# An encoder layer on one core: attention values in groups of eight units in place of four, and no weight splits on Pool

## The chip, the cores and the metric

The kernel runs on one core of one Trainium2 chip. The metric is device time in microseconds (us), the median over several executions. A profile of one execution goes with it. Engines are named PE (TensorE, with PEld for its weight loads), DVE (VectorE), ACT (ScalarE), POOL (GpSimd) and SP (SyncE, which here only issues DMAs).

## The reference, cut to what matters

One encoder layer in float32: 2048 tokens, model width 1024. A joint input projection feeds two head groups, whose outputs are normalised, put side by side, projected and added to the residual; a SwiGLU FFN and a last RMSNorm follow.

```python
h = rmsnorm(x, g_norm_mix[l])
proj = h @ w_in[l]                       # 8 + 8 + 8 near heads, 8 window heads with 2 key/value heads
oa = neighbourhood_attention(qa, ka, va, na_rpb[l])   # window of 8 x 16 grid neighbours, bias by relative position
ob = windowed_gqa_sink(qb, kb, vb, swa_sink[l])       # |q - k| <= 128, one sink logit per head
o = concatenate([rmsnorm(oa, g_out_na[l]), rmsnorm(ob, g_out_swa[l])], axis=-1)
x = x + o @ w_out[l]
h = rmsnorm(x, g_norm_ffn[l])
x = x + (silu(h @ w_gate[l]) * (h @ w_up[l])) @ w_down[l]
```

In both kinds of attention p = softmax(q k + mask or bias) and o = p v, for each head of 64 columns.

## The kernel before, in words

The program has four phases on the same engines, ordered by semaphores alone: projection (`project_phase`), attention (`attention_phase`), output projection (`mix_phase`) and FFN (`feed_phase`). Products of full precision are made as three products of two-part operands: each weight and activation is split into a high part (a cast) and a low part (the rest). In the profile, PE's products have the line of the statement that issues them.

**Projection, its start.** SP loads `w_in` in slices of 512 KB into four slots (`load_w`), after the first x tile has arrived. The first four slices are the first panel's weights, two of its eight k-steps each. For slices 1 and 2 ACT makes the high part (`split_hi`) and DVE the low part (`split_lo`). For slices 0 and 3 (`BY_POOL`) Pool makes both, by a cast (L346) and a subtract (L348), with semaphores of their own. After them Pool issues three small DMAs for gains and then stores values. ACT and DVE also normalise and split the x tiles (`root`, `turn_hi`, `normed_tile`, `turn_lo`), which PE transposes (`turn_tile`, L552). PE's first product of `token_step` (L584) waits for the low part of slice 0, and each later pair of k-steps for its slice.

**Attention, its units and rounds.** A unit is one tile of 128 queries of one head; two heads go together, so units 2t and 2t+1 are the two heads (e = 0, 1) of tile t. A round is 16 tiles of two heads, 32 units. Rounds 0 to 3 are near attention, rounds 4 to 7 window attention. A near tile has three chunks of 128 keys in the first and last band of four tiles, and four chunks in the two bands between; a window tile has three, at both ends two.

A unit passes through these stages:
- score (PE, L1016 and L1017): two products of the unit's width into one of four banks of PSUM.
- shift (DVE, L963): adds bias or mask, writes the negated scores to one of eight buffers, and takes the minimum.
- exp (ACT, L915), with the sum.
- invert (DVE, L969) and normalise (DVE, L976), two steps behind.
- turn (PE, L1028): a transpose for each chunk, into one of two banks (`tp`).
- copy_turned (ACT, L937): copies the bank to `att_probs_turned` in SBUF.
- values (PE, L1050): for each chunk and head one product with 64 weight columns, so the engine works as 128x64 tiles here (128*64 in the rows) and as 128x128 in score and turn.
- results (DVE, L990): copies the values of four tiles (eight units) out; SP stores them.

**The order on each engine** is written out by `stream`: at step s every engine goes through its list of stages, each for unit s minus the stage's lag. PE's list is score (lag 0), turn (`TURN_LAG`), values (`PV_LAG`). ACT's is copy_turned (`TURN_LAG`), set_sinks (1), exp (0). DVE's is invert (2), shift (0), normalise (2), results (`OUT_LAG` = `PV_LAG` + 1). Steps run on across rounds. Within a step an engine issues in this order and waits in this order.

**The waits around the change.** `turn` waits for the normalised unit and for the copy that frees its bank:

```python
pe.wait_ge(probs_done, UNITS * r + u + 1)
pe.wait_ge(pt_copied, UNITS * r + u + 1)     # pt_copied starts at 2: the copy of unit u-2
```

`copy_turned` waits for the transposes of its unit and, through `pv_done`, for the values that last read the buffer it writes. There are eight buffers for turned units, in two SBUF tensors of four. `values` does nothing except at every fourth unit, where it takes the last four units (two tiles). It waits for the last copy, for the loads of values, and at a band's first tile for the results of two bands ago. `pv_done` counts tiles and starts at `PT_BUFS // 2`; SP's load of the next round's values, DVE's results and Pool's loads for the output projection wait for it. In near rounds Pool makes the bias tables beside all this (L893, 18 instructions in a round). At the end of the last round, PE's first product of the output projection stands behind the last turn and ahead of the last values.

Of the kernel before, what the change touches and what calls it, by code (L numbers as in the profile page):

```python
# [26 lines left out]
ALU = mybir.AluOpType  # L27
# [4 lines left out]
P = 128  # L32
BANK = 512
# [7 lines left out]
NT = S // P  # L41
# [18 lines left out]
def project_phase(nc, x, g_mix, w_in, rpb, cos2, sin2, ident_in, zeros_in, qk_dram, v_near_dram, v_win_dram,  # L60
# [5 lines left out]
    def sem(name):  # L66
        return nc.alloc_semaphore(name)
# [19 lines left out]
    w_hi_done, w_lo_done = sem("w_hi_done"), sem("w_lo_done")  # L87
    w_hi_by_pool, w_lo_by_pool = sem("w_hi_by_pool"), sem("w_lo_by_pool")
    proj_done, panel_read = sem("proj_done"), sem("panel_read")
# [11 lines left out]

    BY_POOL = (0, 3)
    slices = [(p, slice(2 * i, 2 * i + 2), slice(0, BANK)) for p in (2, 0) for i in range(4)]
# [26 lines left out]
    def wait_low(eng, n):  # L130

        if n in BY_POOL:
            eng.wait_ge(w_lo_by_pool, BY_POOL.index(n) + 1)
        else:
            eng.wait_ge(w_lo_done, n + 1 - sum(i < n for i in BY_POOL))

# [206 lines left out]
    def gpsimd():  # L343
        for i, n in enumerate(BY_POOL):
            pool.wait_ge(w_arrived[n], 16)
            nc.gpsimd.tensor_copy(w_part(0, n), raw_of(n)).then_inc(w_hi_by_pool, 1)  # L346
            pool.wait_ge(w_hi_by_pool, i + 1)
            nc.gpsimd.tensor_tensor(w_part(1, n), raw_of(n), w_part(0, n), ALU.subtract) \  # L348
                .then_inc(w_lo_by_pool, 1)
        with nc.allow_non_contiguous_dma(reason="gains, one for each partition"):  # L350
# [51 lines left out]
    def scalar():  # L402
# [11 lines left out]
        load_x(3)  # L414
        split_hi(1)
        split_hi(2)
        turn_hi(1)
        load_x(4)
        root(2, stage_spare)
        for t in range(NT):  # L420
# [3 lines left out]
            n = t + AHEAD  # L424
# [51 lines left out]
    def split_lo(n):  # L476
        dve.wait_ge(w_hi_done, n + 1 - sum(i < n for i in BY_POOL))
        nc.vector.tensor_tensor(w_part(1, n), raw_of(n), w_part(0, n), ALU.subtract) \
            .then_inc(w_lo_done, 1)
# [24 lines left out]
    def vector():  # L504
# [5 lines left out]
        turn_lo(0)  # L510
        split_lo(1)
        split_lo(2)
        turn_lo(1)
# [170 lines left out]
def attention_phase(nc, qk_dram, v_near_dram, v_win_dram, rel_dram, near_mask_in, win_mask_in, sink_in, ident_in, o_dram, mem,  # L684
# [4 lines left out]
    ROUNDS, NEAR_ROUNDS, UNITS = 8, 4, 2 * NT  # L689
    TURN_LAG, PV_LAG, NORM_LAG = 5, 7, 2  # L690
    OUT_LAG = PV_LAG + 1


    SC_BUFS, SN_BUFS, PT_BANKS, PT_BUFS, O_BANKS = 4, 8, 2, 8, 2
    W = 3 * P + 2
# [76 lines left out]
    def turned_buffer(u):  # L772

        i, half = u % PT_BUFS, PT_BUFS // 2
        return pt[i // half][:, i % half]

# [41 lines left out]
    def advance(kind, r):  # L818

        load_keys = kind.near or isinstance(r, int)  # L820
        for b in range(4):
            sp.wait_ge(scored, UNITS * r + 8 * (b + 1))
            load_q(kind, r + 1, b)
            if load_keys:
                load_k(kind, r + 1, b)
                sp.wait_ge(pv_done, PT_BUFS // 2 + NT * r + 4 * (b + 1))
                load_v(kind, r + 1, b)
            store(r, b)
# [67 lines left out]
    def gpsimd(proj):  # L896
        make_bias(0, proj)
        with pool.Fori(1, NEAR_ROUNDS) as r:
            make_bias(r)


        proj.out_weights_stored(pool)
        for k in range(KT):

            pool.wait_ge(shifted, UNITS * (NEAR_ROUNDS + 1) + 12 * k)
            if k == 0:
                pool.wait_ge(pv_done, PT_BUFS // 2 + NT * NEAR_ROUNDS)
            pool.dma_start(f32(w_pool[:, k::KT, :]), out_dram[k]).then_inc(out_weights_in, 16)
# [24 lines left out]
    def copy_turned(kind, r, u):  # L933
        n = kind.chunks(u // 2) * P
        act.wait_ge(p_turned, SN_BUFS + UNITS * r + u + 1)
        act.wait_ge(pv_done, PT_BUFS // 2 + NT * r + u // 2 - 3)
        nc.scalar.copy(turned_buffer(u)[:, 0:n], tp[:, u % 2, 0:n]).then_inc(pt_copied, 1)  # L937
# [41 lines left out]
    def results(kind, r, u):  # L979
# [3 lines left out]
        b = u // 8  # L983
        dve.wait_ge(pv_done, PT_BUFS // 2 + NT * r + 4 * (b + 1))
        dve.wait_ge(o_stored[b % 2], 16 * (2 * r + b // 2 + 1))
# [46 lines left out]
    def values(proj, kind, r, u):  # L1032
        if u % 4 != 3:
            return
        tiles = (u // 2 - 1, u // 2)
        for t in tiles:
            for i in kind.new_portions(t):
                pe.wait_ge(v_in[i], 16 * (r + 1) if kind.near else 16 * (NEAR_ROUNDS + 1))
        if kind.near and u == 3 and isinstance(r, int) and r == 0:
            proj.last_turn_read(pe)  # L1040
        pe.wait_ge(pt_copied, PT_BANKS + UNITS * r + u + 1)
        if tiles[0] % 4 == 0:
            pe.wait_ge(o_copied, 4 * r + u // 8 + 1)
        for t in tiles:
# [10 lines left out]
    def tensor(proj, mix):  # L1055
        pe.sem_inc(p_turned, SN_BUFS)
        pe.sem_inc(pt_copied, PT_BANKS)
        pe.sem_inc(pv_done, PT_BUFS // 2)
        stream(pe, [(0, partial(score, proj)), (TURN_LAG, partial(turn, proj)), (PV_LAG, partial(values, proj))],
# [9 lines left out]
class Memory:  # L1069
# [11 lines left out]
    def __init__(self, nc):  # L1081
# [11 lines left out]
        self.pr = self.at("att_probs", 147456, [P, 8, BANK])  # L1093
        self.pt = [self.at(f"att_probs_turned{i}", off, [P, 4, BANK]) for i, off in enumerate((163840, 177856))]
        self.o_st = self.at("att_o_stage", 172032, [P, 2, BANK])
# [1165 lines left out]
```

## Time and profile before

| | |
|---|---|
| time, median of 3 | 2223.06 us (2222.23 to 2223.48) |
| profiled execution | 2222.28 us, its span 2220.4 us |
| granted clock of PE, mean | 0.998 |
| PE busy | 2188.0 us (99%) |
| DVE busy | 1430.0 us (64%) |
| ACT busy | 930.0 us (42%) |
| Pool busy | 243.3 us (11%) |
| DMA | 393.46 MB, mean 177 GB/s |

The span is what the profiler saw from the first to the last instruction; the execution's time has 1.9 us around it. Busy time counts matmuls whose ends are modelled, and neighbours overlap, so a busy PE is not PE at its peak. Attention reaches from about 432 to 757 us of the span.

### The profile page before, as it was taken

The page shows a single profiled execution, that of the slowest core. Times are in us where ns is not written, and L with a number is a line of the kernel's source. Part 1 is how long each engine was busy: PE and PEld are TensorE (multiplying, and loading weights), DVE is VectorE, ACT ScalarE, POOL GpSimd, SP SyncE. Part 2 cuts the span into 40 slices and gives each one's busy share as a digit, 9 for nine tenths or more (in the row PEclk, how much of TensorE's full clock was granted, in tenths as well). Part 3 has the DMA queues.
Part 4 walks back from the last instruction along what each step waited for, and adds up shares of the span by engine and source line. Part 5 has one row for each costly group of instructions (what it writes and reads, how often), then busy time and mean ns, then how long its engine had stood idle before and what let it go on. Part 6 is the DMA issues. An engine that isn't in the chain of part 4 may idle for free.

```text
span 2220.4 us, 33179 instructions
## 1 busy us (share of the span) xinstructions
PE 2188.0 (99%) x11464; PEld 1814.7 (82%) x11464; DVE 1430.0 (64%) x2765; ACT 930.0 (42%) x1832; POOL 243.3 (11%) x267
## 2 busy tenths in 40 slices
PE   7999999999999999999999999999999999999998
PEld 6888888788888888888888888888888887888887
DVE  4423142499888778776656667765656578575676
ACT  4423121388888633353333335333333334131343
POOL 3370001145100000001121111100000000000000
PEclk9999999999999999999999999999999999999999
DMA  7488425789974376665454558433232286353544
GB/s 229 143 242 275 147 87 154 201 220 252 216 211 143 110 228 217 229 208 190 155 200 166 194 175 293 157 112 102 87 127 81 101 320 226 114 179 103 192 147 154
DMA packets 278149, 393.46 MB, mean 177 GB/s; under 512 B 15530, under 2 KB 182578, under 8 KB 271616
## 3 DMA queue, kind: packets, MB, share of 16 engines
q1 hardware_dynamic: 269040, 366.73, 51.9%
q0 software_dynamic: 6528, 16.07, 2.3%
q10 hardware_dynamic: 2448, 8.91, 1.4%
q8 instruction: 81, 1.33, 0.2%
q14 instruction: 52, 0.43, 0.1%
HBM read 246.16 MB, written 148.70 MB: 178 GB/s over the span
## 4 chain that ended last, share of the span: by engine, by line
PE 93%; DVE 3%; DMA 2%; issue 1%; ACT 1%; POOL 0%; DVEq 0%; ACTq 0%
PE late_psum L2088 12%; PE late_psum L2090 12%; PE late_psum L2089 12%; PE late_psum L2114 6%; PE late_psum L2115 6%; PE late_psum L2116 6%; PE late_psum L1050 4%; PE late_psum L1028 4%; PE late_psum L1432 3%; PE late_psum L584 3%; PE late_psum L586 3%; PE late_psum L585 3%; PE late_psum L1434 3%; PE late_psum L1433 3%; PE late_psum L611 3%; PE late_psum L613 3%
## 5 line engine op out<-in xcount | busy, mean ns | idle before, releaser
L2088 PE MATMUL late_psum<-ff_h,ff_ring 128*128 128x512 f32 x1232 | 479.6, 389 | 1.4 <-DVE ff_acts L1949 1.4
L2090 PE MATMUL late_psum<-ff_h,ff_ring 128*128 128x512 f32 x1232 | 479.3, 389 | 0.0
L2089 PE MATMUL late_psum<-ff_h,ff_ring 128*128 128x512 f32 x1232 | 479.3, 389 | 0.0
L2088 PEld LDWEIGHTS late_psum<-ff_h,ff_ring 128*128 128x128 f32 x1232 | 231.2, 188 | 50.1 <-DVE ff_acts L1949 2.3
L2090 PEld LDWEIGHTS late_psum<-ff_h,ff_ring 128*128 128x128 f32 x1232 | 231.2, 188 | 48.2
L2089 PEld LDWEIGHTS late_psum<-ff_h,ff_ring 128*128 128x128 f32 x1232 | 231.2, 188 | 48.1
L2114 PE MATMUL late_psum<-ff_d,ff_a 128*128 128x512 f32 x616 | 240.0, 390 | 2.1 <-DVE ff_x L2007 1.4
L2116 PE MATMUL late_psum<-ff_d,ff_a 128*128 128x512 f32 x616 | 239.7, 389 | 0.0
L2115 PE MATMUL late_psum<-ff_d,ff_a 128*128 128x512 f32 x616 | 239.7, 389 | 0.0
L2007 DVE TENSOR_TENSOR ff_x<-late_psum,ff_x 128x512 f32<-128x512 f32 x224 | 153.4, 690 | 118.4 <-PE late_psum L2116 117.8
L1907 DVE TENSOR_TENSOR ff_ring<-ff_raw,ff_ring 128x512 fp32r<-128x512 f32 x176 | 130.2, 741 | 104.6 <-ACT ff_ring L1784 104.4
L915 ACT ACTIVATE att_probs<-att_neg_scores,att_negmax 128x385 f32<-128x385 f32 (+3 forms) x256 | 163.7, 639 | 22.0 <-DVE att_negmax L963 20.6
L1799 ACT CAST ff_a<-ff_a 128x768 fp32r<-128x768 f32 (+2 forms) x96 | 81.4, 877 | 206.1 <-DMA ff_a<-acts_scratch 206.0
L1784 ACT CAST ff_ring<-ff_raw 128x512 fp32r<-128x512 f32 x176 | 109.3, 623 | 136.9 <-PE late_psum L2090 135.6
L1907 DVE TENSOR_TENSOR ff_ring<-ff_sums,ff_ring 128x512 fp32r<-128x512 f32 x132 | 94.1, 714 | 112.2 <-ACT ff_ring L1784 111.9
L1028 PE MATMUL late_psum<-ident,att_probs 128*128 128x128 f32 x816 | 133.7, 277 | 10.0 <-ACT att_probs_turned L937 3.8
L2114 PEld LDWEIGHTS late_psum<-ff_d,ff_a 128*128 128x128 f32 x616 | 115.6, 188 | 27.7 <-issue 2.1
L2116 PEld LDWEIGHTS late_psum<-ff_d,ff_a 128*128 128x128 f32 x616 | 115.6, 188 | 24.2
L2115 PEld LDWEIGHTS late_psum<-ff_d,ff_a 128*128 128x128 f32 x616 | 115.7, 188 | 23.6
L1028 PEld LDWEIGHTS late_psum<-ident,att_probs 128*128 128x128 f32 x816 | 100.4, 141 | 40.5 <-issue 16.4
L937 ACT COPY att_probs_turned<-late_psum 128x384 f32<-128x384 f32 (+2 forms) x256 | 124.4, 487 | 18.8 <-PE late_psum L1028 18.5
L976 DVE TENSOR_SCALAR att_probs<-att_probs,att_rtotal 128x384 f32<-128x384 f32 (+2 forms) x256 | 129.7, 507 | 0.1
(153 smaller groups left out, 3947.8 us busy)
## 6 DMA issues: line engine op xcount, KB each, us to landing
acts_scratch<-ff_acts SPq DMA_DIRECT2D x22, 1792.0 KB, 7.6
ff_a<-acts_scratch SPq DMA_DIRECT2D x24, 960.0 KB, 5.1
ff_raw<-in_w_gate SPq DMA_DIRECT2D x44, 512.0 KB, 3.8
ff_raw<-in_w_up SPq DMA_DIRECT2D x44, 512.0 KB, 4.0
ff_d<-down_scratch SPq DMA_DIRECT2D x21, 768.0 KB, 6.5
att_q_stack<-qk_scratch SPq DMA_DIRECT2D x56, 256.0 KB, 5.9
ffn_in_scratch<-mix_h_stage SPq DMA_DIRECT2D x8, 1792.0 KB, 6.2
ff_h<-ffn_in_scratch SPq DMA_DIRECT2D x14, 1024.0 KB, 8.6
```

The costliest lines, as they stand in the source:

```text
L915: nc.scalar.activation(pr[:, i, lo:hi], sn[:, i, lo:hi], ACT.Exp, bias=negmax[:, i:i + 1], scale=-1.0, accum_out=total[:, i:i + 1]).then_i ...
L937: nc.scalar.copy(turned_buffer(u)[:, 0:n], tp[:, u % 2, 0:n]).then_inc(pt_copied, 1)
L976: nc.vector.tensor_scalar(pr[:, i, c0:c0 + n], pr[:, i, c0:c0 + n], rtotal[:, i:i + 1], None, ALU.mult).then_inc(probs_done, 1)
L1028: last = pe.transpose(tp[:, u % 2, j * P:(j + 1) * P], pr[:, i, c0 + j * P:c0 + (j + 1) * P], ident[:])
L1907: nc.vector.tensor_tensor(ff.ring[m % TURNS][:, 1], weight_of(m), ff.ring[m % TURNS][:, 0], ALU.subtract) \
L2007: nc.vector.tensor_tensor(to, down_bank(e, j), to, ALU.add).then_inc(added, 1)
L2088: pe.matmul(out_bank, whi[:, k], hhi[:, :, k], start=(k == 0 and not onto), stop=False, skip_group_check=onto)
L2089: pe.matmul(out_bank, whi[:, k], hlo[:, :, k], start=False, stop=False, skip_group_check=onto)
L2090: last = pe.matmul(out_bank, wlo[:, k], hhi[:, :, k], start=False, stop=(k == 3), skip_group_check=onto)
L2114: pe.matmul(bank, hi, dhi, start=(i == 0 and not onto), stop=False, skip_group_check=onto)
L2115: pe.matmul(bank, hi, dlo, start=False, stop=False, skip_group_check=onto)
L2116: last = pe.matmul(bank, lo, dhi, start=False, stop=(i == n - 1), skip_group_check=onto)
```

## The change

Two edits that don't touch each other.

- In the projection Pool makes no split. ACT makes the high parts and DVE the low parts of slices 0 to 3, in order, at the place where slices 1 and 2 were split. Pool begins with the DMAs of the gains.
- In attention `values` runs at every eighth unit, over four tiles. `TURN_LAG` goes from 5 to 6 and `PV_LAG` from 7 to 8 (so `OUT_LAG` from 8 to 9). There are three SBUF tensors of four buffers: units 4 to 7 of a group use the second, units 0 to 3 the third and the first in turn. `copy_turned` waits by group: the upper half for the values of the group before, the lower half for those of two groups before. `pv_done` starts at 8.

```diff
     w_hi_done, w_lo_done = sem("w_hi_done"), sem("w_lo_done")
-    w_hi_by_pool, w_lo_by_pool = sem("w_hi_by_pool"), sem("w_lo_by_pool")
     proj_done, panel_read = sem("proj_done"), sem("panel_read")
...
-    BY_POOL = (0, 3)
     slices = [(p, slice(2 * i, 2 * i + 2), slice(0, BANK)) for p in (2, 0) for i in range(4)]
...
-        if n in BY_POOL:
-            eng.wait_ge(w_lo_by_pool, BY_POOL.index(n) + 1)
-        else:
-            eng.wait_ge(w_lo_done, n + 1 - sum(i < n for i in BY_POOL))
+        eng.wait_ge(w_lo_done, n + 1)
...
     def gpsimd():
-        for i, n in enumerate(BY_POOL):
-            pool.wait_ge(w_arrived[n], 16)
-            nc.gpsimd.tensor_copy(w_part(0, n), raw_of(n)).then_inc(w_hi_by_pool, 1)
-            pool.wait_ge(w_hi_by_pool, i + 1)
-            nc.gpsimd.tensor_tensor(w_part(1, n), raw_of(n), w_part(0, n), ALU.subtract) \
-                .then_inc(w_lo_by_pool, 1)
         with nc.allow_non_contiguous_dma(reason="gains, one for each partition"):
...
         load_x(3)
-        split_hi(1)
-        split_hi(2)
+        for n in range(4):
+            split_hi(n)
         turn_hi(1)
...
     def split_lo(n):
-        dve.wait_ge(w_hi_done, n + 1 - sum(i < n for i in BY_POOL))
+        dve.wait_ge(w_hi_done, n + 1)
         nc.vector.tensor_tensor(w_part(1, n), raw_of(n), w_part(0, n), ALU.subtract) \
...
         turn_lo(0)
-        split_lo(1)
-        split_lo(2)
+        for n in range(4):
+            split_lo(n)
         turn_lo(1)
...
     ROUNDS, NEAR_ROUNDS, UNITS = 8, 4, 2 * NT
-    TURN_LAG, PV_LAG, NORM_LAG = 5, 7, 2
+    TURN_LAG, PV_LAG, NORM_LAG = 6, 8, 2
     OUT_LAG = PV_LAG + 1
-    SC_BUFS, SN_BUFS, PT_BANKS, PT_BUFS, O_BANKS = 4, 8, 2, 8, 2
+    SC_BUFS, SN_BUFS, PT_BANKS, O_BANKS = 4, 8, 2, 2
+    GROUP, PV_BASE = 8, 8
     W = 3 * P + 2
...
-        i, half = u % PT_BUFS, PT_BUFS // 2
-        return pt[i // half][:, i % half]
+        first = 2 if u // GROUP % 2 == 0 else 0
+        return pt[1 if u % GROUP >= 4 else first][:, u % 4]
...
                 load_k(kind, r + 1, b)
-                sp.wait_ge(pv_done, PT_BUFS // 2 + NT * r + 4 * (b + 1))
+                sp.wait_ge(pv_done, PV_BASE + NT * r + 4 * (b + 1))
                 load_v(kind, r + 1, b)
...
             if k == 0:
-                pool.wait_ge(pv_done, PT_BUFS // 2 + NT * NEAR_ROUNDS)
+                pool.wait_ge(pv_done, PV_BASE + NT * NEAR_ROUNDS)
             pool.dma_start(f32(w_pool[:, k::KT, :]), out_dram[k]).then_inc(out_weights_in, 16)
...
         act.wait_ge(p_turned, SN_BUFS + UNITS * r + u + 1)
-        act.wait_ge(pv_done, PT_BUFS // 2 + NT * r + u // 2 - 3)
+        group = u // GROUP
+        act.wait_ge(pv_done, PV_BASE + NT * r + GROUP // 2 * (group if u % GROUP >= 4 else group - 1))
         nc.scalar.copy(turned_buffer(u)[:, 0:n], tp[:, u % 2, 0:n]).then_inc(pt_copied, 1)
...
         b = u // 8
-        dve.wait_ge(pv_done, PT_BUFS // 2 + NT * r + 4 * (b + 1))
+        dve.wait_ge(pv_done, PV_BASE + NT * r + 4 * (b + 1))
         dve.wait_ge(o_stored[b % 2], 16 * (2 * r + b // 2 + 1))
...
     def values(proj, kind, r, u):
-        if u % 4 != 3:
+        if u % GROUP != GROUP - 1:
             return
-        tiles = (u // 2 - 1, u // 2)
+        tiles = range(u // 2 - GROUP // 2 + 1, u // 2 + 1)
         for t in tiles:
             for i in kind.new_portions(t):
                 pe.wait_ge(v_in[i], 16 * (r + 1) if kind.near else 16 * (NEAR_ROUNDS + 1))
-        if kind.near and u == 3 and isinstance(r, int) and r == 0:
+        if kind.near and u == GROUP - 1 and isinstance(r, int) and r == 0:
             proj.last_turn_read(pe)
         pe.wait_ge(pt_copied, PT_BANKS + UNITS * r + u + 1)
-        if tiles[0] % 4 == 0:
-            pe.wait_ge(o_copied, 4 * r + u // 8 + 1)
+        pe.wait_ge(o_copied, 4 * r + u // 8 + 1)
         for t in tiles:
...
         pe.sem_inc(pt_copied, PT_BANKS)
-        pe.sem_inc(pv_done, PT_BUFS // 2)
+        pe.sem_inc(pv_done, PV_BASE)
         stream(pe, [(0, partial(score, proj)), (TURN_LAG, partial(turn, proj)), (PV_LAG, partial(values, proj))],
...
         self.pr = self.at("att_probs", 147456, [P, 8, BANK])
-        self.pt = [self.at(f"att_probs_turned{i}", off, [P, 4, BANK]) for i, off in enumerate((163840, 177856))]
+        self.pt = [self.at(f"att_probs_turned{i}", off, [P, 4, BANK]) for i, off in enumerate((163840, 177856, self.O_TILES + 8192))]
         self.o_st = self.at("att_o_stage", 172032, [P, 2, BANK])
         self.att_stats = [self.at(f"att_{n}", 176128 + 32 * i, [P, 8]) for i, n in enumerate(("negmax", "total", "rtotal"))]
         self.win_mask = self.at("att_win_mask", 176256, [P, 3 * P])
```

## Rows read from the trace of the kernel before

**Rows 1.** First part of the page: busy us, share of the span, instructions.
```profile
PE 2188.0 (99%) x11464; PEld 1814.7 (82%) x11464; DVE 1430.0 (64%) x2765; ACT 930.0 (42%) x1832; POOL 243.3 (11%) x267
```
**Rows 2.** Busy time by stretch: three near rounds, three window rounds (stretch, length, engines).
```profile
456.17:584.04 127.87, 124.99 (x1202) 103.72 (x1204) 118.64 (x400) 110.18 (x289) 63.98 (x54) 1.00 1.04 251
615.10:723.60 108.50, 106.03 (x1023) 88.82 (x1022) 97.04 (x397) 97.71 (x313) 5.01 (x7) 1.00 0.56 172
```
**Rows 3.** Timeline of a window round: start, length, engine, idle before.
```profile
655.53 0.47 ACT L937 COPY att_probs_turned<-late_psum 128x384 f32<-128x384 f32 x1
655.62 1.53 PE L1050 MATMUL late_psum<-att_probs_turned,att_values 128*64 128x128 f32 x24
...
656.50 0.47 ACT L937 COPY att_probs_turned<-late_psum 128x384 f32<-128x384 f32 x1
...
657.88 0.62 DVE L963 CUSTOM_DVE_ANT_0 att_neg_scores<-late_psum,att_win_mask,att_neg_scores 128x384 f32<-128x384 f32 x1 [0.78 <-issue]
...
658.14 0.48 ACT L937 COPY att_probs_turned<-late_psum 128x384 f32<-128x384 f32 x1 [0.56 <-PE late_psum L1028]
...
658.75 0.68 DVE L990 COPY att_o_stage<-late_psum 128x512 f32<-128x512 f32 x1
...
659.15 0.46 ACT L937 COPY att_probs_turned<-late_psum 128x384 f32<-128x384 f32 x1
...
659.76 0.52 PE L1028 MATMUL late_psum<-ident,att_probs 128*128 128x128 f32 x3
...
660.06 0.62 ACT L915 ACTIVATE att_probs<-att_neg_scores,att_negmax 128x385 f32<-128x385 f32 x1 [0.45 <-DVE att_negmax L963]
...
660.21 1.53 PE L1050 MATMUL late_psum<-att_probs_turned,att_values 128*64 128x128 f32 x24
...
660.68 0.46 ACT L937 COPY att_probs_turned<-late_psum 128x384 f32<-128x384 f32 x1
```
**Rows 4.** Timeline of the weight loads in the same period.
```profile
657.08 0.19 PEld L1016 LDWEIGHTS late_psum<-att_k_stack,att_q_stack 128*128 128x128 f32 x1 [0.17 <-issue]
...
659.73 0.31 PEld L1028 LDWEIGHTS late_psum<-ident,att_probs 128*128 128x128 f32 x3 [0.31 <-issue]
```
**Rows 5.** Chain of waits in order of time: start, length, what, blocks of values.
```profile
461.92 1.90 PE late_psum L1050 x32
...
651.32 1.24 PE late_psum L1050 x20
...
655.69 1.46 PE late_psum L1050 x24
```
**Rows 6.** Timeline of a near round, tiles of four chunks.
```profile
456.10 1.97 PE L1050 MATMUL late_psum<-att_probs_turned,att_values 128*64 128x128 f32 x32
...
459.29 0.59 ACT L937 COPY att_probs_turned<-late_psum 128x512 f32<-128x512 f32 x1
...
460.49 0.57 ACT L937 COPY att_probs_turned<-late_psum 128x512 f32<-128x512 f32 x1
...
461.85 1.97 PE L1050 MATMUL late_psum<-att_probs_turned,att_values 128*64 128x128 f32 x32
```
**Rows 7.** Timeline of a near round, three chunks, Pool at work beside DVE.
```profile
470.17 0.91 DVE L976 TENSOR_SCALAR att_probs<-att_probs,att_rtotal 128x384 f32<-128x384 f32 x1
...
471.54 0.90 DVE L976 TENSOR_SCALAR att_probs<-att_probs,att_rtotal 128x384 f32<-128x384 f32 x1
```
**Rows 8.** Timeline of the start, and the median of DVE's splits from their line's view.
```profile
10.42 1.01 ACT L381 CAST hT<-late_psum 128x1024 fp32r<-128x1024 f32 x1 [0.76 <-PE late_psum L552]
...
12.76 2.35 POOL L348 TENSOR_TENSOR w_lo<-w_raw,w_hi 128x1024 fp32r<-128x1024 f32 x1
13.29 4.88 DVE L478 TENSOR_TENSOR w_lo<-w_raw,w_hi 128x1024 fp32r<-128x1024 f32 x2 [0.37 <-ACT w_hi L393]
...
15.25 0.77 PE L584 MATMUL late_psum<-w_hi,hT 128*128 128x512 f32 x1 [1.45 <-POOL w_lo L348]
...
15.63 1.45 POOL L346 CAST w_hi<-w_raw 128x1024 fp32r<-128x1024 f32 x1 [0.53 <-DMA w_raw<-in_w_in]
...
18.09 1.21 DVE L461 TENSOR_TENSOR hT<-late_psum,hT 128x1024 fp32r<-128x1024 f32 x1
...
L478 DVE TENSOR_TENSOR w_lo<-w_raw,w_hi x14: 1214/1221/2901, 13.3 to 310.0; 128x1024 fp32r<-128x1024 f32 x14
```

## The prediction

> **What bounds the kernel now.** The page's first part [rows 1] has TensorE (PE) busy for 99% of the span, which would make PE the bound everywhere. But matmul ends are modelled, so I read the attention stretches on their own. The table by stretch [rows 2] has one line for three near rounds and one for three window rounds: 127.87 us and 108.50 us, so 12 groups of eight units each, 10.66 us and 9.04 us per group. VectorE (DVE) and ScalarE (ACT) are each about 90% busy there (ACT 97.71 of 108.50). Three engines near full at once means that waits between them decide, and those stand in the order of time.
>
> Numbers in brackets below are units inside a group of the window part. In the timeline [rows 3], PE starts one group's values at 655.62. Then come score and transposes of the next step, and ACT's copy starts at 658.14 after 0.56 idle, released by PE's transposes: 2.52 us from values to copy. The next copy starts 1.01 later (659.15) and takes 0.46. PE's third transposes after that first one start at 659.76, 0.61 behind this copy's start. Values start again at 660.21, so 1.06 from copy to values. 2.52 + 1.01 + 1.06 = 4.59 us, the whole period of a four-unit group. So the loop that sets the time is values, score, transposes, ACT's copy and exp, next copy, transposes two units on, values. PE is not bound by its own work there: the row of weight loads [rows 4] shows 0.31 idle before those last transposes, which lie at 0.14 behind the end of the copy (659.61).
>
> Why this loop exists: `turn` writes unit u into one of two banks and waits for the copy of unit u-2. ACT's order in a step is copy, then exp, so the copy of the next step stands behind an exp, which stands behind DVE's shift of that step. PE can therefore be two steps ahead of ACT, whatever the score buffers would allow.
>
> **The change, part by part.**
>
> *Lag 6 and 8 in place of 5 and 7.* Turn lag 6 lets PE be one step further ahead of DVE's normalise. But PE's turn and ACT's copy both move by one, so the two-bank wait is exactly as tight: copy of unit u-2 before transposes of unit u. I give the lag no gain, since the copy is what ends last in rows 3; at most it could give what such waits on normalise cost, a few us.
>
> *The third half-buffer.* Lower halves alternate between two buffers, the upper half uses one. An upper half of group g needs values of group g-1, which PE issues in step 8g+7; ACT copies unit 8g+4 in step 8g+10, behind PE's own transposes of that step. No new wait ends last. Results on DVE move with the values (still one step behind them), so do SP's load of values and store: each by at most one step, and the loads serve a round that is 32 steps long. Zero for these.
>
> *Eight units at once.* PE runs one block of 48 products (64 where a tile has four chunks) in place of two of 24 (32). Blocks of 20 and 32 take 1.24 and 1.90 [rows 5]: 0.055 per product and 0.14 per block; 24 take 1.46. So 48 take 2.78, 64 take 3.66. Beside that 0.14, some 0.20 is lost at a block's entry (the last turn lasts 0.45 from its start to the values in rows 3, and 0.17 of idle stands before the loads [rows 4]). Halving the 64 blocks gives PE 32 x 0.34 = 10.9 us. That counts only where PE's own work sets the period.
>
> The loop with a block of eight, window part:
> - values to first copy: 2.52 + (48 - 24) x 0.055 = 3.84.
> - the last turn ahead of the next values is now seven steps behind the first turn in place of three. It waits for the copy two units before it, so five ACT units lie between the first copy and that one, not one. An undisturbed ACT unit (copy 655.53 to copy 656.50) is 0.97: 4.85.
> - DVE's copy of results (0.68) lies in this stretch. In rows 3 it shows as 0.45 idle before the exp at 660.06, and the copy at 660.68 is 2.54 behind that at 658.14, in place of 1.94: 0.60.
> - copy to values: 1.06.
> Sum 10.35 us for eight units, against 2 x 4.59 = 9.18 now: +1.17. ACT has nothing to do for the difference: at the values' start it has work for 5 exps and copies at most (three units of 0.97 from the copy that released the turn, of which 1.06 is gone: 1.85 us), and then idles until 3.84, about 2 us per group in place of 0.5 per block. DVE starves beside it: its 0.78 of idle at 657.88 becomes about 2 to 3 us. Four sink copies in one group of a round and shorter edge tiles nearly cancel; I take +1.2. Bounds: +0.6 if the results' copy costs nothing, +1.4 if the sinks' copies count fully.
>
> Near part, four-chunk tiles [rows 6]: values to copy 3.19 (456.10 to 459.29), copy to copy 1.20, copy to values 1.36 (460.49 to 461.85), sum 5.75. After: 3.19 + 32 x 0.055 = 4.95, five units of 1.20 = 6.00, the results about 0.4 (DVE is faster than ACT here, so part is absorbed), 1.36: 12.7 against 11.5. Three-chunk tiles as in the window part: 10.35. Mean 11.5 against the measured 10.66: +0.87. That is without Pool. Pool works for half of the near part (63.98 of 127.87 [rows 2]) and slows DVE's normalise beside it: there a DVE unit is 1.37 (470.17 to 471.54 [rows 7]), against ACT's 0.97. Now DVE's gaps take most of that up; in the longer loop four DVE units stand in a row without a gap, 4 x 0.4 = 1.6, and for four-chunk tiles about 1.2. With Pool always on this makes +2.27, half the time +1.57; some of Pool's time falls into the block of values, where DVE idles, so I take +1.4, bounds +0.87 and +2.27.
>
> How many: 32 groups, 31 intervals; the last has no scores behind it and runs differently, so 15 near and 15 window. The fill before the first values is a wash: the first values come five steps later, but the steps until then run without the two blocks that lie in them now.
>
> *Tail.* Today the second last block (24 products, 1.46) hides under the last units' softmax; after it stands behind the last transposes: +1.4, between 0 and 2.
>
> *Pool splits none of the weights.* Pool's cast and subtract end at 15.11, and PE starts at 15.25 [rows 8]. Beside Pool, DVE's two subtracts take 4.88, against a median of 1.22 alone. After: ACT's cast of slice 0 (1.05) follows its copy at 11.43, DVE's subtract ends near 13.8 to 14.1, so PE starts 1.1 to 1.4 earlier. The other pairs keep ahead (a slice feeds six products). The last slice arrives about 15.6 (Pool's second cast starts at 15.63), so ACT's next copy waits until 16.7 and DVE's turn-low until 17.9, against 18.09 now: no loss, and the third tile's transposes may take back 0.3. Pool's three small gain loads now go out at the start, beside the first x tile; they land in 4 us and could delay it by 0 to 1. Net -0.9, bounds -1.5 and +0.5.
>
> The Trainium skill (TensorEngine Tiling (Array Packing), Key Properties) says that changing the tiling mode drains the engine; the values run as 128x64 tiles and the rest as 128x128. The trace's 0.17 idle before each switch bears this out, and by this rule alone the change would bring the 10.9 us worked out above. It is the first rival.
>
> **Sum.** Window 15 x 1.2 = 18.0; near 15 x 1.4 = 21.0; tail 1.4; start -0.9: +39.5 us. The profiled execution took 2222.28 us (span 2220.4), 0.78 under the median of 2223.06; 2222.28 + 39.5 = 2261.8, on the median 2262.6. I say 2262.
>
> **Rivals.**
> 1. PE is the bound, as its 99% say, and the drained switches are the cost: 10.9 us fewer, start -0.9: about 2211, faster. For: the 0.17 idles, and PE's own work for four window units, 4.59 - 0.18 of wait, is close to the loop. Against: the exact 0.14 from copy end to turn. It decides only if ACT could work through the block, that is if PE could be four steps ahead of ACT; two banks don't let it. 7%.
> 2. The long loop holds, but half as strong: the lag takes away waits on normalise that my average of today holds, and Pool's contention is absorbed. 15 x 0.6 + 15 x 0.5 = 16.5, start -0.9: about 2239. 13%.
> 3. DVE beside Pool sets the near part fully, 15 x 2.27 = 34, with 21 in the window part and 2 at the tail: 2279 and more. 7%.
> 4. The losses cancel the switches exactly: no change, 2%.
>
> **How the numbers follow.** The forecast's mechanism has 71%: its own bounds give 2222 + 9 + 13 - 1.5 = 2243 and 2222 + 21 + 34 + 2 + 0.5 = 2280. The range 2240 to 2280 leaves out rival 1, some of rival 2 and the far end of rival 3. About 0.2% (4.4 us) is what a measurement of this kernel can tell from none. Faster 7%, same 2%, slower 91%.
>
> **What would show it.** Right: the period from values to values is 10.2 to 10.5 in window rounds; ACT has one idle of about 2 us per group, released by PE's transposes; the block of 48 lasts about 2.8; each of the last turns starts about 0.14 behind a copy's end; PE's first product starts near 14. Wrong: window groups of 8.8 us with PE never waiting for a copy (rival 1), or ACT's idle under 1 us per group (rival 2). A wait on `pv_done` before ACT's copy would mean that I read the buffers wrongly, and a first x tile later than 4.8 that the gains cost more than I gave them.

## The result, and the profile after

The changed kernel takes 2259.32 us (median of 4, 2257.96 to 2260.38) against 2222.64 for the kernel before (2222.23 to 2223.48): 1.0163 times as long, 95% interval 1.0151 to 1.0176. So it is 36.7 us slower; 2262 was forecast. The profiled execution took 2259.73 us, its span is 2258.1, 37.7 more than before's 2220.4.

The first part of the page, and the table of two stretches with 12 groups of eight units each, near and window; the columns are those of [rows 2].

```profile
PE 2193.8 (97%) x11464; PEld 1808.0 (80%) x11464; DVE 1426.5 (63%) x2767; ACT 928.0 (41%) x1834; POOL 232.0 (10%) x263
```

```profile
488.68:630.62 141.94, 127.11 (x1200) 100.27 (x1199) 110.03 (x398) 107.86 (x297) 41.52 (x36) 1.00 0.84 207
640.97:762.26 121.29, 108.39 (x1022) 86.59 (x1021) 96.66 (x399) 97.19 (x314) 4.28 (x6) 1.00 0.45 144
```

The work is the same. In the window stretch DVE has 96.66 us and ACT 97.19, as before (97.04 and 97.71 in [rows 2]), but the stretch is 121.29 us long in place of 108.50. PE's weight loads are busy for 86.59 of 121.29, 71%, where it was 82%. So in the window part nothing got slower; the engines wait more, and a group takes 10.11 us in place of 9.04. The two near stretches can't be held against each other in this way: this one begins a round later than that of [rows 2], and Pool is busy for 41.52 us in it, for 63.98 in that one. The table of starts below has the same groups on both sides.

The timeline of one window group, to be held beside [rows 3]:

```profile
681.39 2.62 PE L1040 MATMUL late_psum<-att_probs_turned,att_values 128*64 128x128 f32 x44
...
684.74 0.62 DVE L954 CUSTOM_DVE_ANT_0 att_neg_scores<-late_psum,att_win_mask,att_neg_scores 128x384 f32<-128x384 f32 x1 [2.01 <-issue]
...
684.93 0.48 ACT L928 COPY att_probs_turned<-late_psum 128x384 f32<-128x384 f32 x1 [1.58 <-PE late_psum L1019]
...
685.61 0.68 DVE L981 COPY att_o_stage<-late_psum 128x512 f32<-128x512 f32 x1
...
686.02 0.46 ACT L928 COPY att_probs_turned<-late_psum 128x384 f32<-128x384 f32 x1
...
686.93 0.62 ACT L905 ACTIVATE att_probs<-att_neg_scores,att_negmax 128x385 f32<-128x385 f32 x1 [0.45 <-DVE att_negmax L954]
...
687.54 0.46 ACT L928 COPY att_probs_turned<-late_psum 128x384 f32<-128x384 f32 x1
...
688.14 0.52 PE L1019 MATMUL late_psum<-ident,att_probs 128*128 128x128 f32 x3 [0.65 <-ACT att_probs_turned L928]
...
690.45 0.48 ACT L928 COPY att_probs_turned<-late_psum 128x384 f32<-128x384 f32 x1
...
691.07 0.52 PE L1019 MATMUL late_psum<-ident,att_probs 128*128 128x128 f32 x3
...
691.52 2.84 PE L1040 MATMUL late_psum<-att_probs_turned,att_values 128*64 128x128 f32 x48
```

Values start at 681.39 and ACT's first copy at 684.93, 3.54 later, after 1.58 of idle (2.52 and 0.56 before). Copies follow at 686.02 and 687.54, with DVE's copy of results between them, and after three more units of 0.97 the sixth copy at 690.45. PE's last turn starts at 691.07, 0.14 behind that copy's end, and the next values at 691.52. 3.54 us to the first copy, 2.61 to the third, 2.91 to the sixth and 1.07 to the values make 10.13, the whole period. ACT and DVE now run dry beside the block, for 1.58 and 2.01 us.

Where the 37.7 us of span went, by the starts of the blocks of values in both traces (the block that ends a group):

| stretch | before | after | difference | forecast |
|---|---|---|---|---|
| start to first score | 431.63 | 431.05 | -0.6 | -0.9 |
| first score to the first such block | 19.16 | 19.05 | -0.1 | 0 |
| 15 near intervals | 159.48 | 180.52 | +21.0 | +21.0 |
| 16 window intervals, the last among them | 145.40 | 161.61 | +16.2 | +18.0 |
| last block to end | 1464.73 | 1465.87 | +1.1 | +1.4 |

### The profile page after: what moved, and what is told of

Same layout as the page of the kernel before. It is cut to its first block, busy times and chain, and to the rows that moved or that the text cites. A ratio compares the mean times of both kernels' runs of the same rounds, so it can differ in the third digit from the quotient of the medians.

```text
span 2258.1 us, 33185 instructions
## 1 busy us (share of the span) xinstructions
PE 2193.8 (97%) x11464; PEld 1808.0 (80%) x11464; DVE 1426.5 (63%) x2767; ACT 928.0 (41%) x1834; POOL 232.0 (10%) x263
## 4 chain that ended last, share of the span: by engine, by line
PE 88%; DVE 6%; issue 3%; DMA 2%; ACT 1%; DVEq 0%; ACTq 0%; SPq 0%
PE late_psum L2078 12%; PE late_psum L2080 11%; PE late_psum L2079 11%; PE late_psum L2104 6%; PE late_psum L2106 6%; PE late_psum L2105 6%; PE late_psum L1040 4%; PE late_psum L1422 3%; PE late_psum L1019 3%; PE late_psum L1424 3%; PE late_psum L1423 3%; PE late_psum L600 3%; PE late_psum L602 3%; PE late_psum L601 3%; PE late_psum L575 3%
## 5 line engine op out<-in xcount | busy, mean ns | idle before, releaser
L1019 PEld LDWEIGHTS late_psum<-ident,att_probs 128*128 128x128 f32 x816 | 93.1, 142 | 95.3 <-DVE att_probs L967 60.2
L1774 ACT CAST ff_ring<-ff_sums 128x512 fp32r<-128x512 f32 x132 | 81.4, 618 | 113.5 <-PE late_psum L2080 110.2
```

What stands on the lines that cost most here:

```text
L1019: last = pe.transpose(tp[:, u % 2, j * P:(j + 1) * P], pr[:, i, c0 + j * P:c0 + (j + 1) * P], ident[:])
L1774: nc.scalar.copy(ff.ring[m % TURNS][:, 0], weight_of(m)).then_inc(w_hi_done, 1)
```

## The experiments

Each is compared with the kernel before, which ran again beside each set of experiments (its medians are 2222.58, 2222.89 and 2222.56 us). Ratios are to that kernel; figures "above after" are against the 2259.32 us of the kernel after.

**The two parts alone.** First only the start: ACT and DVE split slices 0 to 3, and Pool none.

```diff
-        split_hi(1)
-        split_hi(2)
+        for n in range(4):
+            split_hi(n)
```

> The kernel before with only the projection's part of the change: Pool splits no slice, ACT and DVE split slices 0 to 3. The kernel after starts its first product at 14.65 us in place of 15.25, and its second tile's copy out lies at 28.34 in place of 28.94. If the start is worth what these rows say: 0.6 us less, about 2222.0. If the early gain loads or the later first gain row cost more further on: 0 or slower by up to 1. If this part had carried some of the loss: slower by 2 or more.

Measured: 2222.76 us against 2222.58, ratio 1.0001 (0.9992 to 1.0010). No difference that can be measured. PE's first product does start earlier, at 14.61, but the second tile's copy is at 28.88 against 28.94 before, so what was gained at the head is gone by then. In the kernel after it was 28.34. The rows of the start differ from run to run by as much as the whole effect: two kernels with the same start, that before and the one with attention alone, have that copy at 28.94 and 30.00.

Then only attention: the diff of the change from the class `Tiles` on.

> The kernel before with only the attention part of the change (groups of eight, lags 6 and 8, third half-buffer). If attention holds the whole loss: 37 us slower, 2260. If the two parts meet somewhere: more than 2 us away from the sum.

Measured: 2261.85 us, ratio 1.0179 (1.0163 to 1.0194), so attention holds the whole loss. The two parts, 39.3 and 0.2 us, add up to 2.8 more than the 36.7 of the whole change. That is over the 2 us named ahead, but the intervals overlap and the profiled span of 2258.2 us is that of after, so whether the parts meet is not resolved.

**The lags.** Groups of eight with the lags of before:

```diff
-    TURN_LAG, PV_LAG, NORM_LAG = 6, 8, 2
+    TURN_LAG, PV_LAG, NORM_LAG = 5, 7, 2
```

> The kernel after, with groups of eight, but with turns at lag 5 and values at lag 7 as before. Theory (the two turned banks tie PE to two steps ahead of ACT, whatever the lag): the same as after within 3 us, 2256 to 2262. Rival (PE is held by DVE's normalise, so the lag matters): 10 us or more slower than after, since each turn would then need a normalise one step later, about 0.9 us in each of 31 groups, 2270 to 2287. Second rival (the longer lag itself costs the time): back near 2225.

Measured: 2258.11 us (ratio 1.0158, 1.0142 to 1.0173), the same as after. This decides a reading that the profile alone leads astray. The waits of after, over 111 us of window rounds (who waited for whom: total, times, longest):

```profile
PEld late_psum L1019 <- DVE att_probs L967: 21.4, 38, 0.9
ACT att_probs_turned L928 <- PE late_psum L1019: 17.9, 11, 1.8
DVE att_neg_scores L954 <- issue: 16.0, 8, 2.2
...
PE late_psum L1019 <- ACT att_probs_turned L928: 7.7, 17, 0.7
```

The first line names DVE's normalise. But with lag 5 each turn needs a normalise one DVE step later, which would show, and the timeline of that run keeps its distances from copy to turn:

```profile
685.89 0.46 ACT L928 COPY att_probs_turned<-late_psum 128x384 f32<-128x384 f32 x1
...
686.49 0.52 PE L1019 MATMUL late_psum<-ident,att_probs 128*128 128x128 f32 x3 [0.65 <-ACT att_probs_turned L928]
```

The turn starts 0.14 behind the copy's end again, and the period is 10.13 again (values at 679.74 and 689.87). The normalise named there had merely ended near the copy's end. The total, too, lies where the theory had it (2256 to 2262). The mirror of this run has groups of four with the new lags:

```diff
-    TURN_LAG, PV_LAG, NORM_LAG = 5, 7, 2
+    TURN_LAG, PV_LAG, NORM_LAG = 6, 8, 2
```

> The kernel before (groups of four, eight buffers, Pool's splits) with turns at lag 6 and values at lag 8. Theory (the lag does not loosen the two-bank wait between PE and ACT): within 3 us of before, 2220 to 2226. Rival (the lag carries a gain, as it removes waits on normalise: those waits in before's window and near stretches add up to some 5 us over six rounds): 4 to 7 us faster. Second rival (the longer pipe costs the time of after): 10 us or more slower.

Measured: 2225.54 us, ratio 1.0010 (1.0000 to 1.0020). The lag brings nothing; the near intervals are 159.5 us again. The 2.7 us above before are at the edge of what the runs resolve. They would fit a longer fill: from the first score to the first pair of blocks it takes 21.95 us in place of 19.16.

**Is PE the bound?** Ten transposes more per group, first in the middle of it (two in each of five turns).

```diff
-        for j in range(kind.chunks(t)):
+        for j in ([0, 1] if u % 8 in (4, 5, 6, 7, 0) else []) + list(range(kind.chunks(t))):
```

> The kernel after with more work for PE where it should have slack: in five steps of each group (the turns of units 4 to 7 and 0, which lie in the middle between two blocks of values) the first two transposes are done twice, the second time with the same result. That is 10 transposes of 0.11 us, 1.1 us per group, 34 us over 31 groups. Theory (from the first copy behind a block on, ACT sets the pace at 0.97 us a unit against PE's 0.68, and the idles before the last four turns in the trace of after, 0.65, 0.20, 0.31 and 0.31, are PE's slack): no more than 6 us slower than after, 2258 to 2266. Rival (PE's own work sets the period): 34 us slower, 2293.

Measured: 2261.35 us (1.0167, 1.0150 to 1.0184), 2.0 above after, where 34 us of work were added. The turns of the timeline carry five transposes, and the period from values to values (681.97 to 692.09) stays 10.12:

```profile
688.72 0.73 PE L1019 MATMUL late_psum<-ident,att_probs 128*128 128x128 f32 x5 [0.43 <-ACT att_probs_turned L928]
689.69 0.74 PE L1019 MATMUL late_psum<-ident,att_probs 128*128 128x128 f32 x5
```

The idle before the waiting turn went from 0.65 to 0.43, and the rest of the new work lies in idle time too. In the middle of a group PE is not the bound, whatever its 97% say. Next, the same ten in the first turn behind a block:

```diff
+        for j in ([0, 1] * 5 if u % 8 == 2 else []) + list(range(kind.chunks(t))):
```

> The kernel after with the same 10 extra transposes per group, but all in one step: the first turn behind a block of values (unit 2 of each group, its first two transposes six times). Theory (what stands between the last turn ahead of a block and the first behind it is on the loop, since ACT has run dry): all of it counts, 1.1 us in each of about 31 groups, 34 us slower than after, 2293. Rival that PE's own work sets the period: the same 34 us, but then the run with the extra work in the middle must show them too. If neither shows them, the loop runs elsewhere (DVE alone).

Measured: 2273.49 us (1.0224, 1.0207 to 1.0242), 14.2 above after. Some of it counts, but not 34 us: this expectation missed. The timeline shows why:

```profile
702.51 1.58 PE L1019 MATMUL late_psum<-ident,att_probs 128*128 128x128 f32 x13
702.86 0.62 DVE L954 CUSTOM_DVE_ANT_0 att_neg_scores<-late_psum,att_win_mask,att_neg_scores 128x384 f32<-128x384 f32 x1 [2.30 <-issue]
703.73 0.68 DVE L981 COPY att_o_stage<-late_psum 128x512 f32<-128x512 f32 x1
704.13 0.48 ACT L928 COPY att_probs_turned<-late_psum 128x384 f32<-128x384 f32 x1 [2.89 <-PE late_psum L1019]
704.63 0.62 DVE L954 CUSTOM_DVE_ANT_0 att_neg_scores<-late_psum,att_win_mask,att_neg_scores 128x384 f32<-128x384 f32 x1
705.12 0.47 ACT L928 COPY att_probs_turned<-late_psum 128x384 f32<-128x384 f32 x1
```

Values had started at 699.29, so the first copy is 4.84 behind them, 1.09 more than behind a block of 48 in after (691.52 to 695.27, 3.75). But DVE works from the score, which lies ahead of the extra transposes. It is done with its copy of results and its second shift by then, and ACT's copies follow at 0.99 instead of waiting for DVE. About 0.6 comes back. So two branches leave the block: turn and copy to ACT, and score, shift, results' copy and shift to ACT's second exp. The second is the later one by some 0.6, if this reading is right. That leads to the same ten transposes in the last turn ahead of a block, where there is no branch:

```diff
+        for j in ([0, 1] * 5 if u % 8 == 1 else []) + list(range(kind.chunks(t))):
```

> The kernel after with the same 10 extra transposes of 0.11 us, now in the last turn ahead of each block of values (unit 1 of a group). Behind the block they cost 0.45 us per window group and 14 us in all, not 34: the trace shows values to ACT's first copy up from 3.75 to 4.84, and the first copy to the third down from 2.54 to 1.96, since DVE's shift and its copy of results run on from the score, which is ahead of the extra work. So behind the block the path is score, shift, results' copy, second shift, exp. Theory: ahead of the block there is no such branch, and all of the 1.1 us count in each of about 31 groups, 34 us slower than after, 2293. Rival (half is absorbed there too, since the loop has slack that I don't see): 14 us, 2273.

Measured: 2291.49 us (1.0307, 1.0292 to 1.0322), 32.2 above after, of 34 added: nearly all of it counts. The window period goes from 10.13 to 11.22. The same work on the same engine costs 2, 14 or 32 us by its place alone.

**The copy of results off the path.**

```diff
-    OUT_LAG = PV_LAG + 1
+    OUT_LAG = 16
```

> The kernel after with DVE's copy of results at lag 16 in place of 9, so that it lies where DVE has nothing to do beside the next block of values, and no longer in the stretch from the first score behind a block. Theory (that stretch, from ACT's first copy to its sixth, is on the path): 0.4 to 0.6 us less in each of about 30 groups, 12 to 17 us faster than after, 2243 to 2247. Rival (PE's own work sets the period): no change, 2259.

Measured: 2262.71 us (1.0181, 1.0165 to 1.0196), 3.4 above after. The total says that the theory is wrong; the trace says otherwise. Where nothing disturbs, window groups take 9.58 us in place of 10.13, 0.55 less, where 0.4 to 0.6 was expected. But elsewhere two blocks of values are 17.92 us apart (543.32 to 561.24), and at a second place 20.27 (639.49 to 659.76). The timeline at the first place, and the table of the stretches at both:

```profile
550.97 0.79 PE L1007 MATMUL late_psum<-att_k_stack,att_q_stack 128*128 128x512 f32 x1 [4.80 <-DMA att_k_stack<-qk_scratch]
```

```profile
545.00:550.00 5.00, 1.16 (x22) 0.92 (x18) 0.48 (x2) 0.70 (x2) 0.00 (x0) 0.91 1.12 203
550.00:555.00 5.00, 4.04 (x14) 3.35 (x15) 2.10 (x7) 1.52 (x4) 0.00 (x0) 0.50 1.08 326
645.00:650.00 5.00, 0.00 (x0) 0.00 (x0) 0.00 (x0) 0.19 (x2) 0.00 (x0) 0.81 1.04 281
650.00:655.00 5.00, 2.05 (x7) 1.90 (x8) 0.87 (x3) 0.30 (x1) 0.00 (x0) 0.50 1.04 251
```

SP stores a band's results and only then goes on to the loads for the next round. With the copy seven steps later, SP stands at that store (its longest wait for DVE's copy in attention is 14.4 us, 8.6 in the kernel before) and the keys come late. PE idles 4.80 us at the first place and 9.28 at the second. The granted clock is 0.50 (1.2 of 2.4 GHz) in both stretches behind, so that the score takes 0.79 in place of 0.48. A new wait in a queue took the gain. The next kernel moves each store behind the next band's loads. The first near round is taken out of the loop for it, and the last store of the loop follows behind it; of the edit only the store itself is shown:

```diff
-            store(r, b)
+            if b:
+                store(r, b - 1)
+            elif not first:
+                store(r - 1, 3)
```

> The run with the results' copy at lag 16 had its groups shortened from 10.13 to 9.58 us in the window part, as the theory wants, but lost it again: SP waits for the later copy ahead of the next loads, PE stood 4.80 us at a score for the keys, and the granted clock fell to 0.50 for some us behind it. This kernel is the same, with SP's store of a band moved behind the loads of the next band, so that no load queues behind the late copy. Theory: the stalls for keys are gone, the groups stay at 9.6, about 0.5 us in 30 groups, 2243 to 2247. Rival (the copy of results is hidden in any case): 2259.

Measured: 2242.75 us (1.0087, 1.0070 to 1.0104), 16.6 faster than after, at the lower edge of the expected 2243 to 2247. The near intervals are 169.8 us in place of 180.5 and the window ones 154.2 in place of 161.6. In the timeline, DVE's copy now lies in its idle time beside the block, and the copies behind the block follow at 1.09 and 0.97:

```profile
667.79 2.62 PE L1047 MATMUL late_psum<-att_probs_turned,att_values 128*64 128x128 f32 x44
...
668.93 0.68 DVE L988 COPY att_o_stage<-late_psum 128x512 f32<-128x512 f32 x1
...
671.33 0.48 ACT L935 COPY att_probs_turned<-late_psum 128x384 f32<-128x384 f32 x1 [1.58 <-PE late_psum L1026]
...
672.42 0.46 ACT L935 COPY att_probs_turned<-late_psum 128x384 f32<-128x384 f32 x1
...
673.39 0.47 ACT L935 COPY att_probs_turned<-late_psum 128x384 f32<-128x384 f32 x1
```

It is still 20 us slower than the kernel before. By the loop's sum that is the five ACT units between block and block, which remain.

**The same with groups of four**, to see whether it beats the kernel before. It has Pool's splits taken out too.

```diff
-    OUT_LAG = PV_LAG + 1
+    OUT_LAG = PV_LAG + 4
```

> The kernel before (groups of four, lags 5 and 7) with Pool splitting no weights and with DVE's copy of results three steps later (lag 11 in place of 8), where DVE idles beside the next block. In groups of four only one ACT unit lies between the first copy behind a block and the one that PE waits for, so the results' copy hardly counts there: theory 2.52 + 0.97 + 1.06 = 4.55 in place of 4.59 per group, 1 to 3 us in all, some more in near rounds, 2219 to 2222. Rival (the results' copy costs as much as with eight): 16 us faster, 2206.

Measured: 2224.51 us, ratio 1.0011 (1.0002 to 1.0020); if anything 2 us slower. The window interval stays 9.17 per two blocks. The rival is out, and so is my own small gain: in the window part the copy of results is hidden in groups of four. The total isn't a clean test of it, as here too PE waits for keys once (0.83 us at 537.16), and the near interval that follows is 12.14 in place of 11.06.

The last kernel is this one with Pool's gain loads held back until the fourth weight slice is there:

```diff
     def gpsimd():
+        pool.wait_ge(w_arrived[3], 16)
```

> The same with Pool's three gain loads held back until the first four weight slices have arrived. In the kernel after, the row of gains g_mix came 0.47 us later than before (DVE's first step at 6.86 in place of 6.39) with these loads beside it. Theory (they are what delays it): DVE's first step back at 6.4, PE's first product some 0.5 us earlier than in the run without this wait, 0.3 to 0.5 us less in all, which the time itself can hardly tell. Rival (the row's arrival just varies): first step at 6.9 again.

Measured: 2224.51 us, ratio 1.0008 (0.9999 to 1.0017). That is no less than without the wait. DVE's first step in this kernel:

```profile
6.95 0.15 DVE L456 TENSOR_SCALAR msq<-ssq 128x1 f32<-128x1 f32 x1 [5.60 <-DMA g_mix_rows<-in_g_mix]
```

6.95, though Pool issues its gain loads only at 15.74; with them out at the start it was 6.49 in one kernel (the start alone), 6.86 in after and 6.89 in the kernel above. So the small loads are not what delays it. Chance alone it need not be either: the three kernels in which Pool splits slices have 6.33 to 6.48, the ten in which it doesn't 6.49 to 6.98. What moves the row is not shown. No version that I ran beats the kernel before.

## Why the prediction was right, step by step, and where it missed

- **The loop's length: right.** The block of 48 was forecast at 2.78 and is 2.77 in the chain of waits. The whole interval behind such a block was forecast at 10.35; the one that has neither sink copies nor edge tiles is 10.35 (772.39 to 782.74). Its terms: values to copy 3.75 (3.84 forecast), first to sixth copy 5.52 (5.45), copy to values 1.07 (1.06). An ACT unit is 0.97. ACT's idle beside the block, about 2 in the forecast, is 1.58 behind 44 products and 1.80 behind these 48.
- **The loop's route: right but for one leg.** The prediction led it from the block over PE's transposes to ACT's first copy, and added DVE's copy of results behind it. With more transposes right behind the block 1.09 us became 0.45 a group, so that leg had some 0.6 to spare: what ends last goes from the score over DVE's shift, its copy of results and its second shift to ACT. The sum is the same on both ways. The expectation of 34 us for that run, which rested on this leg, missed for it.
- **The results' copy, 0.60 a group: nearly right.** Taken off the path it gave 0.40 to 0.55 a window group, 7.4 us over the 16 intervals, and 16.6 us in all. The note that it can count for nothing was right for groups of four.
- **The window part, +18.0: mis-sized, it is +16.2.** The term that failed is my +1.2 for the mean group, that is "sinks and edge tiles nearly cancel". Intervals in a round are 10.12, 10.63, 9.54 and 10.13: sinks add about 0.3, the short edge tiles take 0.8, and two of four blocks have 44 products, not 48. The mean came out at 1.07.
- **The near part, +21.0: it is +21.0, in part by luck.** The sum had +13.0 without Pool and +8.0 for Pool beside DVE. No experiment took Pool away, but Pool does nothing in three intervals of the last near round, nor in those that lead from one near round to the next. The former went from 11.06, 10.94 and 9.61 to 11.63, 12.03 and 10.80 (+2.85), the latter from 9.85 to 11.15 each. All 15 intervals at these sizes make +15.3. The other 5.7 come only in the rounds in which Pool works. Worked out in the same way, the profile of the kernel with attention alone, which has the same attention code, gives +16.8 and 1.7, 18.5 in all. So the part without Pool was set too low (13.0 against 15.3 and 16.8) and that with Pool too high (8.0 against 5.7 and 1.7), and in the profile of after the two misses cancel. That this rest is Pool's is read from the rounds, not tested. Of the 2.6 us between the two profiles 2.2 lie in one interval, 14.19 in place of 12.01, with a lower clock (last section).
- **The lag, zero: right**, shown from both sides.
- **The third half-buffer, no new wait: right.** No wait on values ahead of ACT's copies appears among the waits of the attention part.
- **SP's queue: "zero for these" was right here**, but it is near an edge. Seven more steps on the copy and the keys came late.
- **The start, -0.9: not borne out.** PE's first product was to come 1.1 to 1.4 us earlier and came 0.6 earlier (14.65 in place of 15.25), as DVE's first step came 0.47 later. The trace shows -0.6 in the profile of after, and the kernel with the start alone shows 0.2 more with an interval of about 2 us to either side. The first x tile came at 4.91 in place of 4.80, later by less than the loads were given; that they hold up DVE's first step fell with the last run.
- **Tail, +1.4: +1.1.**
- **Rival 1, the switches: out.** It drew on the Trainium skill (TensorEngine Tiling (Array Packing), Key Properties), which says that changing the tiling mode drains the engine. The idle is there: the weight loads stand still for 0.17 us ahead of the block at 681.39 and again ahead of the score behind it, as in [rows 4]. But the block that went stood in the middle of the group, and there PE now waits for ACT, as the ten transposes showed (2.0 us for 34). So what the missing switches spare PE turns into idle time and can't be seen.

## What to carry to other kernels

Batching work on the busiest engine helped nothing here, because its neighbours hadn't enough queued to work through the batch. Count what they hold at its start (here two buffers, three units, about 1.9 us) and hold it against the batch (2.8 us and the way back to them); what is missing is paid in every period. A busy share of 97 or 99% doesn't say that an engine is the bound; adding the same work at three places of the loop shows where it is. And when a change moves an instruction later, look at every queue that waits for it in order; a run whose total says no may hold a gain and a new wait.

## What the runs showed of the hardware that I had not expected

A long idle in the middle of a busy phase went with a lower granted clock of PE, which stayed low for a while after work was back. Ahead of the keys at 550.97 PE had idled 4.80 us; the clock read 0.91 for 545 to 550 us and 0.50 for 550 to 555, and the score's first product took 0.79 in place of 0.48.

The clock also fell once in the kernel after without any wait for DMA. Two turns in a row waited 1.08 and 1.06 us for a copy (471 to 473 us), and the stretch 472 to 476 has 0.67, where before had 1.00:

```profile
472.00:476.00 4.00, 2.94 (x13) 2.28 (x13) 4.00 (x13) 3.48 (x10) 3.10 (x3) 0.67 1.13 284
```

It is not a fixed cost of this code. In the profile of attention alone the waits in the same group are at most 0.49 us, the clock stays at 1.00, and the interval is 12.01 in place of 14.19. A single wait of 1.09 in after (522.30) left it at 1.00, too. So a wait that empties PE can cost more than its own length. That is a part of the near rounds' loss in this profile which my sum did not name.
